# Moving the operands of TensorE's matmuls by multiples of 32 bytes in SBUF, in a two-block transformer kernel

## The chip, the cores and the metric

The kernel runs on one NeuronCore of one Trainium2 chip. The metric is the device time of one execution in microseconds.

## What is computed

Two transformer blocks, one after the other, on 256 tokens of width 2048, all in float32. Cut to the parts that carry the time:

```
# first block (S = 256 tokens)
mod  = silu(c) @ w_ada + b_ada                          # 2048 x 12288
h    = rms_norm(x) * (1 + scale_a) + shift_a
proj = h @ w_in                                         # 2048 x 5456
mix  = [differential attention, indexed sparse attention](proj)
x    = x + gate_a * rms_norm(mix @ w_o)                 # 2048 x 2048
h    = rms_norm(x) * (1 + scale_f) + shift_f
x    = x + gate_f * rms_norm((silu(h @ w_gate) * (h @ w_up)) @ w_down)   # 2048 x 5632, 5632 x 2048
# second block (16 meta tokens are put ahead: 272; from w_out_2 on 256 and two neighbours: 258)
proj = rmsnorm(h) @ w_in_2                              # 2048 x 3904
mix  = [neighbourhood attention, latent attention with w_q_up_2, w_kv_up_2](proj)
h    = h + mix @ w_out_2
h    = h + (silu(conv(rmsnorm(h) @ w_gate_2)) * (rmsnorm(h) @ w_up_2)) @ w_down_2
```

## The kernel before

All engines are programmed by hand, with semaphores; nothing schedules for them. SBUF is laid out by hand too: `place` hands out addresses one after the other from a cursor that starts at 2208 bytes in each partition.

**Weights.** Every weight matrix goes through the same pipe in units of 512 rows by (mostly) 512 columns, 1 MB. SyncE's queue loads a unit into one of four `raw` slots; ScalarE rounds it to `w_hi` (line 932), VectorE forms the remainder `w_lo` (line 1462); both have two slots, used in turn. A slot of 8192 bytes holds four row tiles of 128 rows, each of 512 columns (2048 bytes); one matmul loads 128 columns (512 bytes) of one of them as its stationary operand.

**Activations.** They are split in the same way: `x_hi` and `x_lo` hold 16 tiles of 128 features by 272 columns, 1088 bytes apart; `hid_hi` and `hid_lo` hold the hidden layer in 44 tiles of 256 columns, 1024 bytes apart.

**Products.** A product in float32 is made of three matmuls, lines 2115, 2116 and 2117: high weights by high activations, high by low, low by high, all three added up in one PSUM bank. `dense` walks over a unit: for each of its four column tiles `m`, over its four feature tiles `k`, three matmuls each, 48 in all, with no wait inside a unit once its first column tile has begun:

```
pe.matmul(out, wh[:, k, c], hi(k0 + k), start=a0, stop=False)
pe.matmul(out, wh[:, k, c], lo(k0 + k), start=False, stop=False)
ins = pe.matmul(out, wl_[:, k, c], hi(k0 + k), start=False, stop=z)
```

The weights are stationary, the activations move. The first block's projections by `w_in` go part by part: 512 features (a group of four feature tiles) against all 11 column blocks, then the next group; so a group meets both weight slots in turn. In `w_o`, `w_gate`, `w_up` and in the second block, the four groups follow each other within a column block, so that groups 0 and 2 always use one weight slot and groups 1 and 3 the other. The down projection of the first block (`down`) moves `hid_hi` and `hid_lo`. The down projection of the second block (`down2`, lines 2796 to 2798) turns the roles round: the hidden tiles are stationary and 512 columns of weights move. The last column block of `w_in` is 336 columns wide, so its row tiles lie 1344 bytes apart in the slot.

**Places modulo 256 bytes**, counted from the cursor's start. Both slots of `w_hi` and both of `w_lo` begin at 0, and every 128 columns in them too. Tile k of `x_hi` is at 64·k, tile k of `x_lo` at 64·k + 64, so both step through 0, 64, 128 and 192 and repeat every four tiles. All tiles of `hid_hi` are at 64, all of `hid_lo` at 128. In the 336 column block of `w_in`, row tile k of the weights is at 64·k.

Of the kernel before, what the change touches and what calls it, by code (L numbers as in the profile page):

```python
# [22 lines left out]
F32R = mybir.dt.float32r  # L23
# [4 lines left out]
P = 128  # L28
D = 2048
KT = D // P  # L30
S = 256
# [5 lines left out]
COLS = 512  # L37
UK = 4
RAW = 4
SPLIT = 2  # L40
# [110 lines left out]
def in1_unit(part, n):  # L151

    return 15 * part + n + (n // 2 + 1 if n < 8 else 4)


def in1_width(n):

    return PROJ1 - 10 * COLS if ORDER_IN1[n] == 10 else COLS
# [69 lines left out]
def program(nc, a):  # L228
    with ExitStack() as ctx:
# [1 line left out]
            return ctx.enter_context(nc.semaphore(name))  # L231


        cursor = [2208]

        def place(name, shape, dt=F32, at=None):
            size = 4 * int(np.prod(shape[1:]))
            if at is None:
                at, cursor[0] = cursor[0], (cursor[0] + size + 31) // 32 * 32
            return nc.alloc_sbuf_tensor_at(name, shape, dt, offset=at)  # L240
# [8 lines left out]

        raw = [place(f"raw{i}", [P, UK * COLS]) for i in range(RAW)]  # L250
        w_hi = [place(f"w_hi{i}", [P, UK * COLS], F32R) for i in range(SPLIT)]
        w_lo = [place(f"w_lo{i}", [P, UK * COLS], F32R) for i in range(SPLIT)]
        x_res = place("x_res", [P, KT, N2])
        x_hi_at = cursor[0]
        x_hi = place("x_hi", [P, KT, N2], F32R)
        cursor[0] += 64
        x_lo_at = cursor[0]
        x_lo = place("x_lo", [P, KT, N2], F32R)
        branch_f = place("branch_f", [P, KT, S], at=x_hi_at)
        xmeta = place("xmeta", [META, D], at=x_lo_at)  # L260
        arena = cursor[0]
        hid_hi = place("hid_hi", [P, FT, S], F32R)
        cursor[0] += 64
        hid_lo = place("hid_lo", [P, FT, S], F32R)
        arena_end = cursor[0]
        cst = place("cst", [P, C_WIDTH])
# [11 lines left out]
        gain = place("gain", [P, 2, KT])  # L278
# [141 lines left out]
        norms, at = {}, dict(sq=0, col=0, presum=0, norm=0, group=0, use=0, split=0)  # L420

        def norm(name, n, dim, groups, uses, split=False, presum=None, given=None, shared=None, direct=0,
                 column=False, own=None):

            norms[name] = dict(n=n, dim=dim, groups=groups, uses=uses, split=split, presum=presum, given=given,
                               shared=shared, direct=direct, column=column or presum is not None or given is not None,
                               own=own or n, first=dict(at))
            tiles = 0 if given is not None else sum(len(g) for g in groups) + (shared is not None)  # L430
            at["sq"] += direct if presum is not None else tiles
            at["col"] += 1 if presum is not None else tiles
            at["presum"] += 1 + tiles - direct if presum is not None else 0
            at["norm"] += 1
            at["group"] += len(groups) if uses else 0
            at["use"] += len(uses)
            at["split"] += len(uses) if split else 0
# [4 lines left out]
        def one(rows=P):  # L442
            return cst[0:rows, C_ONE:C_ONE + 1]
# [7 lines left out]
        kpe = proj2[0:64, T2_KPE, :]  # L451
        kpg = proj2[0:64, T2_CQ, :]
        norm("attn_pre", S, D, [[x_res[:, t, 0:S] for t in range(KT)]],
             [(0, x_res[:, t, 0:S], gain[:, 0, t:t + 1], x_hi[:, t, 0:S], x_lo[:, t, 0:S],
               mod[:, SH_A + t:SH_A + t + 1]) for t in range(KT)], True, given=x_sum)
        norm("diff", S, P, [[dout[:, h, :]] for h in range(8)],
             [(h, dout[:, h, :], lamv[:, 7:8], x_hi[:, h, 0:S], x_lo[:, h, 0:S], None) for h in range(8)], True)
# [1 line left out]
             [(0, branch_a[:, t, :], gain[:, 1, t:t + 1], branch_a[:, t, :]) for t in range(KT)], False,  # L459
             branch_a_ssq, direct=4)  # L460
        norm("ffn_pre", S, D, [[x_res[:, t, 0:S] for t in range(KT)]],
             [(0, x_res[:, t, 0:S], gain[:, 0, t:t + 1], x_hi[:, t, 0:S], x_lo[:, t, 0:S],
               mod[:, SH_F + t:SH_F + t + 1]) for t in range(KT)], True, column=True)
        norm("ffn_post", S, D, [[branch_f[:, t, :] for t in range(KT)]],
             [(0, branch_f[:, t, :], gain[:, 1, t:t + 1], branch_f[:, t, :]) for t in range(KT)], False,
# [43 lines left out]
        def in1_bank(u, m):  # L509

            return bank[(4 * u + m) % IN1_BANKS]
# [76 lines left out]
        K16 = [(4 * q, 4) for q in range(4)]  # L588
        K_O = K16[2:] + K16[:2]
        K44 = [(4 * q, 4) for q in range(8)] + [(32 + 3 * q, 3) for q in range(4)]  # L590
        FOUR = [P] * 4
        TAIL1 = [P, P, PROJ1 - 42 * P]
# [1483 lines left out]
        def _(pe):  # L2076

            d, t, up, ur = Count(), Count(), Count(), Count()
# [9 lines left out]
            def dense(units, rows, hi, lo, n, cols=None, width=COLS, step=1, last_unit=True, base=0, ready=None,  # L2088
# [38 lines left out]
                else:  # L2127
                    t.at += 4

            def xs(n):  # L2130
                return (lambda k: x_hi[:, k, 0:n]), (lambda k: x_lo[:, k, 0:n])

# [196 lines left out]
            for u in range(44):  # L2329
                part, n = divmod(u, 11)  # L2330
                if u == 0:
                    pe.wait_ge(tile_done, 4)
                    pe.wait_ge(bank_freed, 4)
                if n == 0 and part:
                    pe.wait_ge(n_lo, norms["attn_pre"]["first"]["split"] + 4 * part + 4)
                if n in (0, 2, 4, 6):
                    ada_quarter(ADA_IN1 + 2 * part, n // 2)
                ur.at = in1_unit(part, n)
                dense([K16[part]], TAIL1 if in1_width(n) < COLS else FOUR, *xs(S), S, width=in1_width(n),
                      banks=lambda m: in1_bank(u, m), lag=IN1_BANKS,  # L2340
                      tile_ready=None if u else "attn_pre")
                if n == 6:
                    ada_columns(ADA_IN1 + 2 * part)
                if n == 7:
                    s = ADA_IN1 + 2 * part + 1
                    pe.wait_ge(beside_used, 4 * part + 4)
                    pe.wait_ge(ada_copied, s)
                    for j in range(4):
                        ins = pe.matmul(bank[7][:, j:j + 1], acc_beside[:, P * j:P * j + P], one(), start=True,
                                        stop=True)  # L2350
                    ins.then_inc(ada_cols, 1)
                if part == 3 and n in (5, 7, 8, 10):
                    rotate_rows({5: 0, 7: 1, 8: 2, 10: 3}[n])
                if u == 23:
                    pe.wait_ge(vec_in, 16 * VEC_LOADS)
                    for j in range(3):
                        ins = pe.transpose(bank[6][:, P * j:P * j + P], packs[:, 1 + j, :], ident)
                    ins.then_inc(packs_turned, 1)
# [211 lines left out]
            def out1(i, ready=None, bank_ready=None):  # L2570
                dense(K_O, FOUR, *xs(S), S, step=2, ready=ready, bank_ready=bank_ready)
                ada_sum(i + ADA_OUT1)
# [21 lines left out]
            spread("ffn_pre")  # L2594

            def mlp1(i, tile_ready=None, ada_block=None):
                dense(K16, FOUR, *xs(S), S, tile_ready=tile_ready,
                      step=2 if ada_block is not None else (lambda j: 9 if j == 0 else 1) if tile_ready else 1)
                if ada_block is not None:
                    pe.wait_ge(up_freed, up.value(4))  # L2600
                    ada_sum(ada_block, bank[7])
                dense(K16, FOUR, *xs(S), S, base=4, bank7=None if ada_block is None else ada_block + 1)
            mlp1(0, "ffn_pre")
            loop(4, (8, 4, 12, 4), lambda i: mlp1(i + 1, ada_block=i + ADA_MLP1))
            loop(6, (8, 4, 8, 4), lambda i: mlp1(i + 5))
# [227 lines left out]
```

## Time and profile before

| what | value |
|---|---|
| median of 3 runs | 2583.48 us |
| lowest, highest | 2576.24, 2583.70 us |
| the profiled execution, its own time | 2583.03 us |
| span of the profiled execution | 2581.2 us |
| granted TensorE clock, mean over the span | 0.979 of full speed |

All rows come from the profiled execution. Its time is 1.8 us more than its span, which runs from the first to the last instruction. PE is TensorE's matmuls, PEld its weight loads, DVE VectorE, ACT ScalarE, POOL GpSimd. Matmuls overlap in the profile, each with the one behind it, so the time that a matmul takes from the stream is read from start to start and not from its duration.

### The profile page before, as it was taken

The page shows a single profiled execution, that of the slowest core. Times are in us where ns is not written, and L with a number is a line of the kernel's source. Part 1 is how long each engine was busy: PE and PEld are TensorE (multiplying, and loading weights), DVE is VectorE, ACT ScalarE, POOL GpSimd, SP SyncE. Part 2 cuts the span into 40 slices and gives each one's busy share as a digit, 9 for nine tenths or more (in the row PEclk, how much of TensorE's full clock was granted, in tenths as well). Part 3 has the DMA queues.
Part 4 walks back from the last instruction along what each step waited for, and adds up shares of the span by engine and source line. Part 5 has one row for each costly group of instructions (what it writes and reads, how often), then busy time and mean ns, then how long its engine had stood idle before and what let it go on. Part 6 is the DMA issues. An engine that isn't in the chain of part 4 may idle for free.

```text
span 2581.2 us, 45664 instructions
## 1 busy us (share of the span) xinstructions
PE 2475.4 (96%) x18966; PEld 2296.1 (89%) x18966; DVE 1439.2 (56%) x1918; ACT 1032.2 (40%) x1332; POOL 292.0 (11%) x372
## 2 busy tenths in 40 slices
PE   6999988989999999999989998999999999999999
PEld 4999847979999999999979997778899999998877
DVE  3687657966674444444455555655655555554443
ACT  3533244344434343333334335443444444443332
POOL 5000122410100000011113002103000000000000
PEclk8999989989999999999989999999999999999999
DMA  9887864977786555555554451324455555554553
GB/s 353 290 288 268 286 211 168 337 271 237 249 294 200 184 185 189 178 185 186 179 146 149 139 160 54 126 71 131 132 188 185 179 179 179 180 185 169 193 202 131
DMA packets 263858, 504.18 MB, mean 195 GB/s; under 512 B 17152, under 2 KB 26283, under 8 KB 263467
## 3 DMA queue, kind: packets, MB, share of 16 engines
q1 hardware_dynamic: 257899, 494.97, 57.3%
q10 hardware_dynamic: 5840, 7.52, 0.9%
q8 instruction: 87, 1.43, 0.2%
q14 instruction: 32, 0.26, 0.0%
HBM read 498.04 MB, written 2.10 MB: 194 GB/s over the span
## 4 chain that ended last, share of the span: by engine, by line
PE 78%; DVE 8%; ACT 4%; issue 4%; DMA 3%; SPq 1%; ACTq 1%; POOL 1%; DVEq 0%; POOLq 0%
PE bank L2115 21%; PE bank L2117 20%; PE bank L2116 20%; ACT w_hi L932 3%; DVE w_lo L1462 3%; PE bank L2798 3%; PE bank L2796 3%; PE bank L2797 3%; PE bank L2150 1%; DMA raw<-in_w_in 1%; DVE ada_acc L1490 1%; DVE tmp L1596 1%; SPq L643 1%; PE bank L2259 1%; DMA staged<-in_w_ada 1%
## 5 line engine op out<-in xcount | busy, mean ns | idle before, releaser
L1462 DVE TENSOR_TENSOR w_lo<-raw,w_hi 128x2048 fp32r<-128x2048 f32 (+3 forms) x386 | 862.7, 2235 | 937.6 <-ACT w_hi L932 937.3
L2115 PE MATMUL bank<-x_hi,w_hi 128*128 128x256 f32 (+2 forms) x4608 | 1316.6, 286 | 37.1 <-DVE w_lo L1462 20.3
L2117 PE MATMUL bank<-x_hi,w_lo 128*128 128x256 f32 (+2 forms) x4608 | 1306.4, 283 | 0.0
L2116 PE MATMUL bank<-x_lo,w_hi 128*128 128x256 f32 (+2 forms) x4608 | 1300.7, 282 | 0.0
L932 ACT ACTIVATE w_hi<-raw 128x2048 fp32r<-128x2048 f32 (+3 forms) x386 | 718.7, 1862 | 1027.7 <-PE bank L2117 745.3
L2115 PEld LDWEIGHTS bank<-x_hi,w_hi 128*128 128x128 f32 x4608 | 872.2, 189 | 74.7 <-issue 41.3
L2116 PEld LDWEIGHTS bank<-x_lo,w_hi 128*128 128x128 f32 x4608 | 872.0, 189 | 1.2 <-issue 1.2
L2117 PEld LDWEIGHTS bank<-x_hi,w_lo 128*128 128x128 f32 x4608 | 871.8, 189 | 0.0
L2117 PE MATMUL bank<-hid_hi,w_lo 128*128 128x256 f32 x704 | 198.5, 282 | 0.0
L2115 PE MATMUL bank<-hid_hi,w_hi 128*128 128x256 f32 x704 | 196.8, 280 | 0.9 <-DVE w_lo L1462 0.9
L2116 PE MATMUL bank<-hid_lo,w_hi 128*128 128x256 f32 x704 | 197.1, 280 | 0.0
L797 POOL TENSOR_TENSOR hid_lo<-gpad,hid_hi 128x256 f32 x88 | 61.0, 726 | 996.4 <-ACT hid_hi L1417 503.2
L2796 PE MATMUL bank<-w_hi,hid_hi 128*128 128x512 f32 x352 | 138.4, 393 | 2.1 <-DVE gpad L2057 1.4
L2798 PE MATMUL bank<-w_lo,hid_hi 128*128 128x512 f32 x352 | 140.0, 398 | 0.0
L2797 PE MATMUL bank<-w_hi,hid_lo 128*128 128x512 f32 x352 | 138.0, 392 | 0.0
L2115 PEld LDWEIGHTS bank<-hid_hi,w_hi 128*128 128x128 f32 x704 | 133.7, 190 | 1.5 <-issue 1.5
L2116 PEld LDWEIGHTS bank<-hid_lo,w_hi 128*128 128x128 f32 x704 | 132.2, 188 | 0.0
L2117 PEld LDWEIGHTS bank<-hid_hi,w_lo 128*128 128x128 f32 x704 | 131.7, 187 | 0.0
L1490 DVE SCALAR_TENSOR_TENSOR ada_acc<-raw,csilu,ada_acc 128x512 f32<-128x512 f32 x120 | 97.2, 810 | 3.8 <-DMA raw<-in_w_ada 0.4
L2796 PEld LDWEIGHTS bank<-w_hi,hid_hi 128*128 128x128 f32 x352 | 66.2, 188 | 17.7 <-DVE w_lo L1462 2.0
L2797 PEld LDWEIGHTS bank<-w_hi,hid_lo 128*128 128x128 f32 x352 | 66.2, 188 | 16.2
L2798 PEld LDWEIGHTS bank<-w_lo,hid_hi 128*128 128x128 f32 x352 | 66.1, 188 | 14.3
(337 smaller groups left out, 1662.0 us busy)
## 6 DMA issues: line engine op xcount, KB each, us to landing
raw<-in_w_gate SPq DMA_DIRECT2D x88, 1024.0 KB, 5.2
raw<-in_w_up SPq DMA_DIRECT2D x88, 1024.0 KB, 5.2
raw<-in_w_ada SPq DMA_DIRECT2D x72, 1024.0 KB, 6.5
raw<-in_w_in SPq DMA_DIRECT2D x68, 1024.0 KB, 5.5
raw<-in_w_down SPq DMA_DIRECT2D x64, 1024.0 KB, 5.0
raw<-in_w_down SPq DMA_DIRECT2D x32, 768.0 KB, 4.3
beside<-in_w_ada SPq DMA_DIRECT2D x16, 1024.0 KB, 7.7
raw<-in_w_o SPq DMA_DIRECT2D x16, 1024.0 KB, 6.5
```

Source lines behind the costliest of these rows:

```text
L643: sp.dma_start(staged[4 * s + q][:, :].rearrange("p (k c) -> p k c", k=nk), src).then_inc(staged_in[4 * s + q], 16)
L797: pool.tensor_tensor(lo, gpad[:, m, 0:S], hi, ALU.subtract).then_inc(hid_low, 1)
L932: act.activation(w_hi[ps][:, 0:width], raw[slot][:, 0:width], ACT.Copy).then_inc(hi_ready, 1)
L1462: dve.tensor_tensor(w_lo[ps][:, 0:width], raw[slot][:, 0:width], w_hi[ps][:, 0:width], ALU.subtract).then_inc(raw_free[slot], 1)
L1490: ins = dve.scalar_tensor_tensor(ada_acc[:, :], w, s, ada_acc[:, :], ALU.mult, ALU.add)
L1596: dve.scalar_tensor_tensor(dst, src, gcol, spread_row(name, g, rows, n["n"]), ALU.mult, ALU.mult).then_inc(n_app, 1)
L2115: pe.matmul(out, wh[:, k, c], hi(k0 + k), start=a0, stop=False)
L2116: pe.matmul(out, wh[:, k, c], lo(k0 + k), start=False, stop=False)
L2117: ins = pe.matmul(out, wl_[:, k, c], hi(k0 + k), start=False, stop=z)
L2796: pe.matmul(out, hi, wh[:, k, :], start=j == 0 and k == 0, stop=False)
L2797: pe.matmul(out, lo, wh[:, k, :], start=False, stop=False)
L2798: ins = pe.matmul(out, hi, wl_[:, k, :], start=False, stop=j == 11 and k == nk - 1)
```

## The change

It moves data in SBUF and leaves the instructions, their number, their order and their waits as they are.

- The second slot of `w_lo` begins 64 bytes later: its place is 64 where it was 0. What lies behind it up to `x_hi` moves by 64 too: `x_hi` is now at 64·k + 64. The gap of 64 bytes ahead of `x_lo` goes, so `x_lo` stays where it was, at 64·k + 64, the place of `x_hi`.
- The first block's normalized input no longer uses tiles 1088 bytes apart. In the same memory, `xin_hi` and `xin_lo` (for `w_in`) and `xff_hi` and `xff_lo` (for `w_gate` and `w_up`) have tiles 1024 bytes apart, with a step at each group of four, so that the four tiles of a group share one place.
- The gap of 64 bytes ahead of `hid_lo` goes: its tiles are at 64, as those of `hid_hi`. What lies behind `hid_lo` (constants, scratch) moves 64 bytes down.

Places modulo 256 of the moving tiles, high and low, by group of four feature tiles:

| stream | before | after |
|---|---|---|
| `w_in` | 64k and 64k+64 | (64, 128), (128, 192), (192, 0), (64, 0) |
| `w_gate`, `w_up` | 64k and 64k+64 | (32, 32), (32, 32), (32, 96), (0, 128) |
| `w_down` | 64 and 128 | 64 and 64 |
| `w_o`, second block | 64k and 64k+64 | 64k+64 and 64k+64 |

```diff
-        cursor = [2208]
+        first = 2208
+        cursor = [first]
...
-        w_lo = [place(f"w_lo{i}", [P, UK * COLS], F32R) for i in range(SPLIT)]
+        w_lo = []
+        for i, gap in enumerate((0, 64)):
+            cursor[0] += gap
+            w_lo.append(place(f"w_lo{i}", [P, UK * COLS], F32R))
         x_res = place("x_res", [P, KT, N2])
         x_hi_at = cursor[0]
         x_hi = place("x_hi", [P, KT, N2], F32R)
-        cursor[0] += 64
         x_lo_at = cursor[0]
         x_lo = place("x_lo", [P, KT, N2], F32R)
+
+        def spaced(name, phases):
+
+            tiles = []
+            for part, start in enumerate((x_hi_at, x_lo_at)):
+                tiles.append([place(f"{name}{part}_{k}", [P, S], F32R, at=start + 4 * S * k + 256 * (k // 4) +
+                                    (phases[k // 4][part] - (start - first)) % 256) for k in range(KT)])
+            return tiles
+        xin_hi, xin_lo = spaced("xin", [(64, 128), (128, 192), (192, 0), (64, 0)])
+        xff_hi, xff_lo = spaced("xff", [(32, 32), (32, 32), (32, 96), (0, 128)])
...
         hid_hi = place("hid_hi", [P, FT, S], F32R)
-        cursor[0] += 64
+        cursor[0] += 0
         hid_lo = place("hid_lo", [P, FT, S], F32R)
...
-             [(0, x_res[:, t, 0:S], gain[:, 0, t:t + 1], x_hi[:, t, 0:S], x_lo[:, t, 0:S],
+             [(0, x_res[:, t, 0:S], gain[:, 0, t:t + 1], xin_hi[t][:, :], xin_lo[t][:, :],
...
-             [(0, x_res[:, t, 0:S], gain[:, 0, t:t + 1], x_hi[:, t, 0:S], x_lo[:, t, 0:S],
+             [(0, x_res[:, t, 0:S], gain[:, 0, t:t + 1], xff_hi[t][:, :], xff_lo[t][:, :],
...
+            def tiles(hi, lo):
+
+                return (lambda k: hi[k][:, :]), (lambda k: lo[k][:, :])
...
-                dense([K16[part]], TAIL1 if in1_width(n) < COLS else FOUR, *xs(S), S, width=in1_width(n),
+                dense([K16[part]], TAIL1 if in1_width(n) < COLS else FOUR, *tiles(xin_hi, xin_lo), S, width=in1_width(n),
...
-                dense(K16, FOUR, *xs(S), S, tile_ready=tile_ready,
+                dense(K16, FOUR, *tiles(xff_hi, xff_lo), S, tile_ready=tile_ready,
...
-                dense(K16, FOUR, *xs(S), S, base=4, bank7=None if ada_block is None else ada_block + 1)
+                dense(K16, FOUR, *tiles(xff_hi, xff_lo), S, base=4, bank7=None if ada_block is None else ada_block + 1)
```

## Rows read from the trace of the kernel before

**Rows 1.** The page: span, and TensorE's busy time.

```profile
span 2581.2 us, 45664 instructions
...
PE 2475.4 (96%) x18966; PEld 2296.1 (89%) x18966; DVE 1439.2 (56%) x1918; ACT 1032.2 (40%) x1332; POOL 292.0 (11%) x372
```

**Rows 2.** Stretches of w_in, w_gate/w_up, w_gate_2/w_up_2, w_down_2: busy (count), clock, DMA share, GB/s.

```profile
43.00:323.00 280.00, 274.94 (x2258) 257.72 (x2259) 203.42 (x278) 107.32 (x119) 26.55 (x25) 0.99 0.82 287
...
556.00:1068.00 512.00, 505.15 (x4260) 500.92 (x4261) 278.55 (x226) 206.87 (x194) 30.00 (x41) 1.00 0.64 212
...
1812.00:2327.00 515.00, 509.37 (x4224) 505.04 (x4224) 287.14 (x334) 220.72 (x275) 26.34 (x40) 1.00 0.55 177
2328.00:2578.00 250.00, 248.69 (x1088) 201.26 (x1088) 103.92 (x57) 87.98 (x58) 2.62 (x4) 1.00 0.51 175
```

**Rows 3.** Groups of TensorE's matmuls by line and shape, whole span: count, busy, mean ns.

```profile
L2115 PE MATMUL bank<-x_hi,w_hi 128*128 128x256 f32 x3040 | 859.2, 283 | 23.1 <-DVE w_lo L1462 16.3 <-DVE x_lo L1584 6.4
...
L2115 PE MATMUL bank<-x_hi,w_hi 128*128 128x258 f32 x960 | 275.9, 287 | 9.7 <-DVE x_lo L1582 4.5 <-DVE w_lo L1462 4.0 <-DVE x_res L2010 0.9
...
L2115 PE MATMUL bank<-hid_hi,w_hi 128*128 128x256 f32 x704 | 196.8, 280 | 0.9 <-DVE w_lo L1462 0.9
L2115 PE MATMUL bank<-x_hi,w_hi 128*128 128x272 f32 x544 | 162.7, 299 | 4.3 <-DVE x_lo L1582 3.3 <-ACT proj L1360 1.0
...
L2796 PE MATMUL bank<-w_hi,hid_hi 128*128 128x512 f32 x352 | 138.4, 393 | 2.1 <-DVE gpad L2057 1.4 <-DVE w_lo L1462 0.7
```

**Rows 4.** Timeline, w_up: first matmul of two column tiles, 12 apart (start, duration).

```profile
826.61 0.28 PE L2115 MATMUL bank<-x_hi,w_hi 128*128 128x256 f32 x1
...
828.01 0.28 PE L2115 MATMUL bank<-x_hi,w_hi 128*128 128x256 f32 x1
```

**Rows 5.** Timeline, w_gate_2: first matmul of two column tiles, 12 apart.

```profile
2056.79 0.28 PE L2115 MATMUL bank<-x_hi,w_hi 128*128 128x258 f32 x1
...
2058.23 0.28 PE L2115 MATMUL bank<-x_hi,w_hi 128*128 128x258 f32 x1
```

**Rows 6.** Timeline, w_q_up_2, a slow stretch: two matmuls six apart.

```profile
1602.30 0.43 PE L2115 MATMUL bank<-x_hi,w_hi 128*64 128x272 f32 x1
...
1603.66 0.43 PE L2115 MATMUL bank<-x_hi,w_hi 128*128 128x272 f32 x1
```

**Rows 7.** Instructions of each product line, 826.9 to 829.4 us (w_up): duration ns min/median/max.

```profile
L2115 PE MATMUL bank<-x_hi,w_hi x7: 276/277/279, 827.0 to 829.1; 128*128 128x256 f32 x7
...
L2116 PE MATMUL bank<-x_lo,w_hi x8: 276/279/280, 826.7 to 829.2; 128*128 128x256 f32 x8
...
L2117 PE MATMUL bank<-x_hi,w_lo x8: 278/281/283, 826.8 to 829.3; 128*128 128x256 f32 x8
```

**Rows 8.** The same view, 1212.9 to 1215.4 us (w_down).

```profile
L2115 PE MATMUL bank<-hid_hi,w_hi x8: 279/279/279, 1212.8 to 1215.3; 128*128 128x256 f32 x8
...
L2116 PE MATMUL bank<-hid_lo,w_hi x7: 280/280/280, 1213.0 to 1215.1; 128*128 128x256 f32 x7
...
L2117 PE MATMUL bank<-hid_hi,w_lo x8: 282/282/282, 1212.7 to 1215.2; 128*128 128x256 f32 x8
```

**Rows 9.** Timeline, w_down: first matmul of two groups of four tiles, 12 apart.

```profile
1212.84 0.28 PE L2115 MATMUL bank<-hid_hi,w_hi 128*128 128x256 f32 x1
...
1214.25 0.28 PE L2115 MATMUL bank<-hid_hi,w_hi 128*128 128x256 f32 x1
```

**Rows 10.** Timeline, w_in, a 336 column block: 12 matmuls of its second column tile.

```profile
114.37 0.28 PE L2115 MATMUL bank<-x_hi,w_hi 128*128 128x256 f32 x1
...
115.80 0.28 PE L2115 MATMUL bank<-x_hi,w_hi 128*80 128x256 f32 x1
```

**Rows 11.** Groups, 556 to 1068 us (w_gate, w_up): VectorE's and ScalarE's splits.

```profile
L1462 DVE TENSOR_TENSOR w_lo<-raw,w_hi 128x2048 fp32r<-128x2048 f32 x88 | 201.6, 2291 | 225.1 <-ACT w_hi L932 225.1
...
L932 ACT ACTIVATE w_hi<-raw 128x2048 fp32r<-128x2048 f32 x88 | 168.6, 1915 | 232.9 <-PE bank L2117 191.6 <-DMA raw<-in_w_gate 23.0 <-DMA raw<-in_w_up 17.1
```

## The prediction, made before the changed kernel was run

> **What bounds the kernel now.** I read the page first, then the stretches of the large products, then TensorE's groups by shape, and last the timeline inside one unit.
>
> The page says TensorE: busy 2475.4 of 2581.2 us [rows 1]. The stretches say that this holds where the change acts: in w_gate/w_up PE is busy 505.15 of 512 us, in w_gate_2/w_up_2 509.37 of 515, in w_down_2 248.69 of 250, at a granted clock of 1.00 of 2.4 GHz [rows 2]. Waits between units are small, so what counts is the distance from one matmul's start to the next within a unit. Nothing is waited for there; any time beyond the columns themselves is TensorE's own.
>
> That distance is not the plain one. Twelve starts of w_up cover 1.40 us, 116.7 ns each [rows 4]; 256 columns at 2.4 GHz are 106.7. In w_gate_2 twelve cover 1.44 us, 120.0 ns for 258 columns, where 107.5 would do [rows 5]. At the lower clock the excess is gone: six matmuls of 272 columns take 1.36 us, 226.7 ns each, exactly 272 columns at 1.2 GHz [rows 6]. So at full clock some 10 ns of every matmul are lost, and only where TensorE reads twice as fast.
>
> Does the loss depend on addresses? The rows say so twice. First, by tile: in w_up, where the moving tiles step through four places, instructions of one shape last 276 to 283 ns [rows 7]; in w_down, where every high tile stands at one place and every low tile at one, all of a line last the same to the nanosecond (279, 280, 282) [rows 8]. Second, by weights: in the 336 column block the weights step through the places too, the moving tiles are those of any other block, and twelve starts cover 1.43 us, 119.2 ns each [rows 10]. Moving the weights alone is worth 2.5 ns a matmul, there to the worse.
>
> **A rule against this change.** The Trainium skill says that TensorE has two independent SBUF read ports, one for the moving operand and one for the weight load, and that loading the next weights takes no read bandwidth from the running matmul (TensorE: Matmul & The Clock Gate, Part 2: What happens when you issue a matmul). By that rule addresses of the two operands cannot matter, and the sum below would be zero. The 336 column block [rows 10] and the durations by place [rows 7, 8] disagree with it; it stays as the first rival.
>
> **The change, part by part.** No instruction, DMA or wait is added, removed or reordered, so there is nothing to cost but the distance between starts. I price it by the spread of durations of one shape. Duration and distance go together: w_down's three lines add to 841 ns [rows 8], 4 more than w_up's medians, and three of its starts cover 1.41/4 = 0.3525 us against 0.350, 2.5 ns more [rows 4, 9]. The cheapest of each of the three lines in w_up add to 276 + 276 + 278 = 830 ns, the medians to 277 + 279 + 281 = 837, the dearest to 279 + 280 + 283 = 842 [rows 7]. Per matmul the cheapest places are therefore worth 7/3 = 2.3 ns less than the median, the dearest 5/3 = 1.7 ns more. Which place is cheap when the low weights of one slot have moved as well, no row shows; so every term has a bound on each side. The lower bound is not nothing, since the spread allows more, and a loss is not excluded.
>
> - *w_gate and w_up.* 11 blocks by 2 matrices by 4 units by 48 are 4224 matmuls; the stretch holds 4260 with the small ones [rows 2]. Each group now stays at one place in one weight slot, so all of a group can sit at a cheap place instead of passing through four. Bounds: 4224 x 1.7 = +7.2 us and 4224 x -2.3 = -9.7 us. I take the cheap end, because here high, low and group can each have a place of their own; this is a choice and the rows do not force it.
> - *w_in.* 40 full units of 48 and 4 of 36 are 2064. Groups 0 to 2 keep low 64 behind high, as before and as w_down has it, and w_down's twelve take 1.41 us [rows 9] against 1.40 [rows 4]: holding that relation at a fixed place gains nothing by itself. The DMA share is 0.82 in this stretch, so part of a gain would be waited away [rows 2]. I take half: 2064 x -1.15 = -2.4 us; bounds -4.7 and +3.5.
> - *w_down.* 704 x 3 = 2112 [rows 3]. Its three durations add to 841 [rows 8]; the cheapest in w_up to 830, 3.7 ns less a matmul. High and low at one place, and low weights moved in one slot, is a relation that no row shows. I take half: 2112 x -1.85 = -3.9 us; bounds -7.8 and +3.6 (at 1.7 ns).
> - *w_o, second block.* x_hi moves onto the place of x_lo. That is 768 matmuls of w_o, 960 x 3 = 2880 of 258 columns, about 544 x 3 = 1632 of 272 [rows 3], and 2112 of w_up_2: 7392. Half the units have their low weights moved. All places still step, so I take zero; bounds 7392 x -2.3 = -17.0 and 7392 x 1.7 = +12.6 us.
> - *w_down_2.* 352 x 3 = 1056, with the hidden tiles stationary [rows 3]. Zero; bounds -2.4 and +1.8.
> - *Everything behind hid_lo* moves 64 bytes. Of 18966 matmuls [rows 1] 3 x 5600 are products of the shapes shown [rows 3] and 192 products with narrower weights; that leaves 1974 small ones; at 1.7 ns that is 3.4 us either way. I take zero.
>
> Sum: -9.7 - 2.4 - 3.9 = -16.0 us on the profiled execution's 2583.03: **2567 us**. That execution is 0.5 us under the median of the runs, so nothing is corrected.
>
> A faster stream must still be fed. A unit of 48 at 114.4 ns takes 5.5 us; ScalarE's and VectorE's splits of a unit take 1.915 and 2.291 us, one behind the other 4.2 us, with two slots [rows 11]. That cover holds; if it were gone, the first matmul of each unit would wait for w_lo, as it already does for 16.3 us in all [rows 3].
>
> **The rivals.**
>
> 1. *Addresses do nothing.* The ports are independent and the differences between places cancel over a unit, because the moving operand passes all places anyway in 1024 bytes. For it: w_down with fixed places (1.41) is within 0.01 us of w_up with stepping ones (1.40) [rows 4, 9]. Against it: the 336 column block. Time 2583.
> 2. *The fixed places are the dear ones.* Place: w_gate/w_up and w_in, 4224 + 2064 = 6288 matmuls. If groups at one place settle to the rhythm of the 336 column block, each costs 119.2 - 116.7 = 2.5 ns more: +15.7 us, 2599. It decides as soon as those 6288 are slower by 1.2 ns (7.7 us). For it: the only row in which the weights' places moved is the slower one [rows 10], and w_down, the only stream at fixed places, is not faster. Against it: 830 and 842 in one unit show that cheap places exist.
> 3. *Given back in the second block.* The first block gains 16 and the 6624 matmuls of the second block's stepping streams (7392 less w_o's 768) land on dear pairs, since x_hi and x_lo now meet the same place: 6624 x 1.7 = +11.3 us, 2578. Nothing excludes it; it needs all pairs to be dear at once, where the steps spread them.
> 4. *Cheap everywhere.* -9.7 - 4.7 - 7.8 - 17.0 - 2.4 = -41.6 us, 2541. It needs the second block to gain from places that still step.
>
> **How the numbers follow.** A measurement of this kernel tells about 0.3% from no change, 7.7 us. Forecast (2553 to 2575): 0.50. Rival 1: 0.13. Rival 2: 0.17. Rival 3: 0.12, which I split in halves between faster and same. Rival 4: 0.08. So faster 0.50 + 0.08 + 0.06 = 0.64, same 0.13 + 0.06 = 0.19, slower 0.17. The range runs from near rival 4 to half of rival 2: 2540 to 2591, with about 0.06 left out below and 0.10 above.
>
> **What the profile after would show.** In w_gate/w_up, twelve starts from one column tile to the next cover 1.37 us, not 1.40, and the durations within a group are constant line by line, as in w_down today: that alone shows that place sets them. In w_down twelve starts cover 1.39 us. In w_gate_2 they stay at 1.44. Instruction counts, DMA volume and the waits of line 2115 stay as they are. If w_gate/w_up's twelve are constant inside a group but at 1.41 or more, the mechanism was right and the place chosen dear (rival 2); if they still read 1.40 in all groups, rival 1. The prediction is wrong above all if the second block, which I put at zero, moves by more than 8 us either way.

## The result and the profile after

The changed kernel takes 2588.8 us (median of 9 runs, 2586.85 to 2593.92) against 2582.98 us for the kernel before on the same chip (9 runs): 1.003 times as long, interval 1.0022 to 1.0039. That is 5.8 us more: a small loss, but a real one, since the two sets of nine runs do not overlap (the slowest before is 2584.33). Forecast were 2567 us. The range (2540 to 2591) holds the time; the sign of the forecast is wrong.

The page of the changed kernel, as [rows 1]:

```profile
span 2586.4 us, 45664 instructions
PE 2477.0 (96%) x18966; PEld 2298.3 (89%) x18966; DVE 1440.9 (56%) x1918; ACT 1032.8 (40%) x1332; POOL 292.1 (11%) x372
```

No instruction came or went. The waits did not move either: the first product line waits 26 times for the low weights, 20.8 us in all, where it waited 27 times and 21.2 us. These are stretches of the changed kernel (w_in; w_gate/w_up; w_down; w_gate_2/w_up_2; w_down_2), the columns as in [rows 2]:

```profile
42.00:324.00 282.00, 277.48 (x2258) 260.10 (x2259) 204.25 (x277) 107.35 (x119) 28.05 (x26) 0.98 0.82 287
556.60:1071.00 514.40, 507.74 (x4259) 503.30 (x4260) 278.13 (x225) 207.09 (x194) 29.41 (x41) 1.00 0.63 211
1070.70:1321.40 250.70, 249.79 (x2130) 249.06 (x2129) 102.99 (x50) 92.56 (x71) 29.50 (x29) 1.00 0.51 173
1814.00:2330.00 516.00, 510.51 (x4224) 506.54 (x4224) 287.11 (x334) 220.64 (x275) 26.37 (x40) 0.99 0.55 177
2331.00:2583.00 252.00, 251.09 (x1088) 201.22 (x1088) 103.76 (x55) 87.82 (x58) 2.62 (x4) 1.00 0.51 173
```

TensorE is as busy as before, its granted clock is the same to 0.01 in each stretch (0.982 over the whole span, 0.979 before), and it takes longer for the same matmuls. The table has the length of each stage, from the start of its first product to the start of its last, and the mean distance from start to start of neighbouring matmuls inside a unit, without pauses and without the matmuls at the lower clock. Both are worked out from the timelines of one profiled execution of each kernel:

```
stage            length us        start to start ns
                 before  after    before   after
w_in             279.6   281.6    117.3    118.3
w_o              106.0   106.4    117.0    117.6
w_gate / w_up    511.3   514.0    117.0 / 116.8   117.5 / 117.5
w_down           251.6   250.6    117.8    117.3
second w_in      212.9   213.2    125.2    125.8
w_gate_2/w_up_2  514.5   515.6    120.0 / 117.8   120.3 / 117.9
w_down_2         249.0   251.3    231.1    233.5
```

These seven add to +7.8 us. The span grew by 5.2, so 2.6 us came back outside them: 1.1 ahead of the first product, which starts at 42.1 us where it started at 43.2, and the rest in small parts between the stages. Nearly all is rate: w_gate and w_up are 2112 matmuls each, at 0.54 and 0.74 ns more make 2.7 us, w_in's 2064 at 1.0 ns make 2.0 us, and w_down_2's 1056 at 2.39 ns make 2.5 us.

Inside the units of the changed kernel, first matmuls 12 apart, in this order: w_up, as [rows 4]; w_down, block 0, the slot that was not shifted; w_down, block 1, the same slot and places; w_gate_2, as [rows 5]; w_down_2.

```profile
826.95 0.28 PE L2128 MATMUL bank<-xff,w_hi 128*128 128x256 f32 x1
828.36 0.28 PE L2128 MATMUL bank<-xff,w_hi 128*128 128x256 f32 x1
...
1095.27 0.28 PE L2128 MATMUL bank<-hid_hi,w_hi 128*128 128x256 f32 x1
1096.62 0.28 PE L2128 MATMUL bank<-hid_hi,w_hi 128*128 128x256 f32 x1
...
1156.63 0.28 PE L2128 MATMUL bank<-hid_hi,w_hi 128*128 128x256 f32 x1
1158.05 0.28 PE L2128 MATMUL bank<-hid_hi,w_hi 128*128 128x256 f32 x1
...
2059.00 0.28 PE L2128 MATMUL bank<-x_hi,w_hi 128*128 128x258 f32 x1
2060.45 0.28 PE L2128 MATMUL bank<-x_hi,w_hi 128*128 128x258 f32 x1
...
2476.01 0.40 PE L2813 MATMUL bank<-w_hi,hid_hi 128*128 128x512 f32 x1
2478.81 0.39 PE L2813 MATMUL bank<-w_hi,hid_hi 128*128 128x512 f32 x1
```

w_up's twelve cover 1.41 us, not the forecast 1.37. w_down has both: 1.35 in block 0, 1.42 in block 1, at the same addresses. w_down_2's twelve take 2.80 us; in the kernel before they took 2.77:

```profile
2471.83 0.39 PE L2796 MATMUL bank<-w_hi,hid_hi 128*128 128x512 f32 x1
...
2474.60 0.39 PE L2796 MATMUL bank<-w_hi,hid_hi 128*128 128x512 f32 x1
```

Durations in the changed kernel (min/median/max), as [rows 7]: w_up, whose group now stays at one place; then w_down's first line in block 0 and in block 1:

```profile
L2128 PE MATMUL bank<-xff,w_hi x7: 278/279/280, 826.9 to 829.1; 128*128 128x256 f32 x7
L2129 PE MATMUL bank<-xff,w_hi x8: 278/279/281, 826.7 to 829.2; 128*128 128x256 f32 x8
L2130 PE MATMUL bank<-xff,w_lo x8: 278/280/282, 826.8 to 829.3; 128*128 128x256 f32 x8
...
L2128 PE MATMUL bank<-hid_hi,w_hi x16: 276/276/276, 1093.9 to 1099.0; 128*128 128x256 f32 x16
...
L2128 PE MATMUL bank<-hid_hi,w_hi x16: 280/280/280, 1156.6 to 1161.9; 128*128 128x256 f32 x16
```

w_up still shows 278 to 282 at a fixed place. In w_down one place has 276 in one block and 280 in another. So a duration belongs to the rhythm that the whole stream is in, and not to the place alone.

The trace of the kernel before shows this already. In w_up's blocks 0 to 9 nearly all units average 116.6 ns, in block 10, another pass of the loop body of blocks 5 to 9 at the same places, 117.8. Twelve starts there take 1.42 us where [rows 4], from block 5, has 1.40:

```profile
1053.43 0.28 PE L2115 MATMUL bank<-x_hi,w_hi 128*128 128x256 f32 x1
...
1054.85 0.28 PE L2115 MATMUL bank<-x_hi,w_hi 128*128 128x256 f32 x1
```

### The profile page after: what moved, and what is told of

It is laid out like the page before. It is cut to its first block, busy times and chain, and to the rows that moved or that the text cites. A ratio compares the mean times of both kernels' runs of the same rounds, so it can differ in the third digit from the quotient of the medians.

```text
span 2586.4 us, 45664 instructions
## 1 busy us (share of the span) xinstructions
PE 2477.0 (96%) x18966; PEld 2298.3 (89%) x18966; DVE 1440.9 (56%) x1918; ACT 1032.8 (40%) x1332; POOL 292.1 (11%) x372
## 4 chain that ended last, share of the span: by engine, by line
PE 78%; DVE 8%; ACT 5%; issue 4%; DMA 3%; SPq 1%; ACTq 1%; POOL 1%; DVEq 0%; POOLq 0%
PE bank L2128 21%; PE bank L2130 20%; PE bank L2129 20%; ACT w_hi L945 3%; DVE w_lo L1475 3%; PE bank L2813 3%; PE bank L2815 3%; PE bank L2814 3%; DMA raw<-in_w_in 2%; PE bank L2167 1%; DVE tmp L1609 1%; SPq L656 1%; DVE ada_acc L1503 1%; PE bank L2276 1%; DMA raw<-in_w_gate 1%
## 5 line engine op out<-in xcount | busy, mean ns | idle before, releaser
L2128 PE MATMUL bank<-x_hi,w_hi 128*128 128x256 f32 (+2 forms) x2512 | 726.2, 289 | 21.6 <-DVE w_lo L1475 11.8
L2129 PE MATMUL bank<-x_lo,w_hi 128*128 128x256 f32 (+2 forms) x2512 | 716.3, 285 | 0.0
L2130 PE MATMUL bank<-x_hi,w_lo 128*128 128x256 f32 (+2 forms) x2512 | 714.9, 285 | 0.0
L2128 PEld LDWEIGHTS bank<-x_hi,w_hi 128*128 128x128 f32 x2512 | 476.2, 190 | 37.6 <-issue 21.9
L2129 PEld LDWEIGHTS bank<-x_lo,w_hi 128*128 128x128 f32 x2512 | 477.6, 190 | 0.7 <-issue 0.7
L2130 PEld LDWEIGHTS bank<-x_hi,w_lo 128*128 128x128 f32 x2512 | 477.5, 190 | 0.0
L2128 PE MATMUL bank<-xff,w_hi 128*128 128x256 f32 x1408 | 397.4, 282 | 8.5 <-DVE w_lo L1475 4.1
L2130 PE MATMUL bank<-xff,w_lo 128*128 128x256 f32 x1408 | 395.2, 281 | 0.0
L2129 PE MATMUL bank<-xff,w_hi 128*128 128x256 f32 x1408 | 393.7, 280 | 0.0
L2128 PEld LDWEIGHTS bank<-xff,w_hi 128*128 128x128 f32 x1408 | 266.4, 189 | 13.2 <-DVE w_lo L1475 5.8
L2129 PEld LDWEIGHTS bank<-xff,w_hi 128*128 128x128 f32 x1408 | 265.0, 188 | 0.0
L2128 PE MATMUL bank<-xin,w_hi 128*128 128x256 f32 (+1 forms) x688 | 198.5, 288 | 5.4 <-DVE w_lo L1475 3.9
L2129 PE MATMUL bank<-xin,w_hi 128*128 128x256 f32 (+1 forms) x688 | 195.2, 284 | 0.0
```

## The experiments

Two theories stood against each other. **A**: an address relation allows several steady rhythms (near 113.3, 116.7 and 117.8 ns from start to start), and how a stretch is entered decides which one it falls into. **B**: each relation has one fixed price. Unless a run is called a single one, ratios are against runs of the kernel before on the same chip; they are the recorded ones and can differ a little from the quotient of the two medians. "Unit means" are start to start distances averaged over one unit, without pauses, from the timeline of the one profiled execution of that run. How far one profile can be trusted is seen in stages that a run leaves alone: w_down takes 251.59 to 251.61 us in the kernel before, gap, stay and stay_again; w_gate and w_up, at their old places in hid, average 117.1 ns there and 116.9 in the kernel before.

**One part of the change at a time, in the kernel before.** *slot*: only the second low slot is shifted.

```diff
-        w_lo = [place(f"w_lo{i}", [P, UK * COLS], F32R) for i in range(SPLIT)]
+        for i, gap in enumerate((0, 64)):
+            cursor[0] += gap
+            w_lo.append(place(f"w_lo{i}", [P, UK * COLS], F32R))
+        cursor[0] += 192
```

So that the moving tiles keep their places modulo 256, 192 more bytes are added behind the slots, and three small tiles stand there.

> The kernel before with the second slot of the low weights 64 bytes later and every moving tile at its old place (three small scratch tensors lie in the room behind the slot). Theory A, rhythms: the distance between starts follows from the relation of the three places, and for one relation the stream can run in more than one steady rhythm (113.3, 116.7, 117.8 ns are seen); which one it takes depends on the state in which a unit begins. So also units in slot 0, whose places are untouched, may change: w_gate/w_up slot 0 between 116.7 and 117.8. Theory B, a fixed price for each set of places: units in slot 0 keep 116.8 in w_gate/w_up and 117.8 in w_down to 0.1 ns, and only slot 1 differs. If the shifted slot is what made the changed kernel slower, 2586 to 2589; if not, 2580 to 2584.

*hid*: only the gap between hid_hi and hid_lo goes.

```diff
         hid_hi = place("hid_hi", [P, FT, S], F32R)
-        cursor[0] += 64
         hid_lo = place("hid_lo", [P, FT, S], F32R)
```

> The kernel before with the gap ahead of the low hidden tiles taken out, nothing else. All units of w_down are then in the relation in which the changed kernel's slot 0 units ran at 113.3 ns five times and at 117.8 nineteen times. Theory A: the 48 units run at 113.3 or at 117.8 and hardly mix, since no unit differs from the next: w_down 0 to 9 us shorter, total 2574 to 2583. Theory B: every unit takes the mean price 116.9: 1.9 us shorter. In w_down_2 both weight slots have the hidden tiles at one place: if this is what cost the changed kernel 2.4 us there, those 2.4 us show here.

*gap*: only x_hi moves onto the place of x_lo.

```diff
+        cursor[0] += 64
         x_hi_at = cursor[0]
         x_hi = place("x_hi", [P, KT, N2], F32R)
-        cursor[0] += 64
         x_lo_at = cursor[0]
```

> The kernel before with the high activation tiles 64 bytes later, on the place of the low ones, nothing else. w_o, w_in_2 and w_up_2 should then show what they show in the changed kernel without the slot's shift: w_o 118.3, w_in_2 126.1, w_up_2 118.2, w_gate_2 119.8, together some 2.5 us more than before; theory B says so to 0.1 ns, theory A lets w_o and w_up_2 differ by 1 ns since they are entered otherwise. w_down stays at 117.8.

Measured: slot 2589.72 us against 2582.94, ratio 1.0023 (1.0011 to 1.0036). hid 2585.28, ratio 1.0015 (1.0004 to 1.0025). gap, a single run, 2596.08 against a single 2583.99. No part by itself gains: slot and hid cost, each beyond its interval, and gap's one run lies above every run of the kernel before on any chip. Not all of gap's 12 us is address: its profile has 4.1 us in w_gate/w_up and 0.5 in w_gate_2/w_up_2, and some 8 us ahead of w_gate, where its clock was lower for longer (0.976 over the span against 0.979) and the rates of w_in and w_o explain only some 2.5. In hid's profile the two stages that it touches cancel, w_down by -2.1 us and w_down_2 by +2.2, so its loss is not located. Twelve starts apart, in slot: w_up in the slot that was not shifted, then in the shifted one.

```profile
827.44 0.28 PE L2120 MATMUL bank<-x_hi,w_hi 128*128 128x256 f32 x1
828.84 0.28 PE L2120 MATMUL bank<-x_hi,w_hi 128*128 128x256 f32 x1
...
833.07 0.28 PE L2120 MATMUL bank<-x_hi,w_hi 128*128 128x256 f32 x1
834.49 0.28 PE L2120 MATMUL bank<-x_hi,w_hi 128*128 128x256 f32 x1
```

The shifted slot is the slower one, 1.42 us against 1.40; over all of w_up 118.0 ns against 117.4, and in w_gate_2 the shifted slot takes 121.3 against 120.0 before. But units in the slot that was not touched got slower too, w_up from 116.8 to 117.4: unit by unit they average 117.0, or 117.7, nearly as their neighbours in the shifted slot (117.9 and 118.1). B has no room for that.

In hid, twelve starts apart in w_down's block 0, and in block 2:

```profile
1100.71 0.28 PE L2114 MATMUL bank<-hid_hi,w_hi 128*128 128x256 f32 x1
1102.07 0.28 PE L2114 MATMUL bank<-hid_hi,w_hi 128*128 128x256 f32 x1
...
1225.58 0.28 PE L2114 MATMUL bank<-hid_hi,w_hi 128*128 128x256 f32 x1
1227.00 0.28 PE L2114 MATMUL bank<-hid_hi,w_hi 128*128 128x256 f32 x1
```

1.36 against 1.42 us at one relation. Unit means: 117.8 in the first unit of block 0, then 113.3 in all eleven others, some 54 us on end; then 117.8 in all of blocks 1 to 3. This is the plainest row for A. hid also settles w_down_2: 233.3 ns, as in the changed kernel, against 231.1 before and in gap. So nearly all of w_down_2's loss comes from hid_hi and hid_lo, its stationary operands, at one place. (The shifted low weights cost it 0.8 ns by themselves, 232.0 in slot, and 0.2 on top of the other in the changed kernel.) In gap, the stepping streams of 256 columns are slower: w_gate/w_up 118.3 ns and 515.4 us, w_up_2 118.2 against 117.8. w_gate_2 is not, at 119.8 against 120.0. For the second block gap was a test that B passed: w_o, the second w_in, w_gate_2 and w_up_2 read there what they read in noslot (below), which gives them the same places, to 0.1 ns.

**The changed kernel with less in it.** *noslot* leaves the low weights' shift out (its 64 bytes stand behind both slots, so that all else stays). *one* moreover puts all moving tiles of w_in, w_gate and w_up at the place at which w_down's stand.

```diff
-            cursor[0] += gap
             w_lo.append(place(f"w_lo{i}", [P, UK * COLS], F32R))
+            cursor[0] += gap
...
+        xin_hi, xin_lo = spaced("xin", [(64, 64)] * 4)
+        xff_hi, xff_lo = spaced("xff", [(64, 64)] * 4)
```

> The changed kernel with the second slot of the low weights back at its old place and all else as changed (the 64 bytes lie behind the slot). Theory A: slot 0 units of w_gate/w_up need not stay at the changed kernel's 116.8 and 117.9, since they are entered from other units; total open, 2575 to 2590. Theory B: slot 0 units stay as in the changed kernel; slot 1 units go back to the price of the old slot. If the shifted slot is the cause of the loss, 2580 to 2584; if the places of the moving tiles are, 2588.

> All moving tiles of w_in, w_gate, w_up and w_down at one place (64), high and low alike, both weight slots at 0: one relation for every unit of 256 columns in those stages. Theory A: a rhythm once entered stays until the next pause, so units run at 113.3 or at 117.8: w_gate and w_up at 113.3 would be 14 us shorter, w_in up to 8, w_down up to 9; at 117.8 they are 4 us longer. Theory B: one price for all units, 116.9 as the mean of the changed kernel's slot 0 in w_down: within 2 us of before.

Measured: noslot 2588.0 us, ratio 1.0012 (1.0000 to 1.0023), at the edge of no change; one 2587.0, ratio 1.0016 (1.0005 to 1.0026). In noslot w_down is at 117.8 ns in all 48 units: the five fast units of the changed kernel are gone, though hid, with the same relation, had eleven. In one, units read 117.8 or 113.3 and little else; here w_up's block 9 and block 10, passes of one loop body over the same addresses:

```profile
1012.07 0.28 PE L2128 MATMUL bank<-xff,w_hi 128*128 128x256 f32 x1
1013.48 0.28 PE L2128 MATMUL bank<-xff,w_hi 128*128 128x256 f32 x1
...
1056.50 0.28 PE L2128 MATMUL bank<-xff,w_hi 128*128 128x256 f32 x1
1057.86 0.28 PE L2128 MATMUL bank<-xff,w_hi 128*128 128x256 f32 x1
```

**Other places.** *scan* holds high and low together, at 0, 32, 96, 128 for w_in's groups and 160, 192, 224, 0 for those of w_gate and w_up; *scan2* keeps them apart. Both have noslot's low weights and hidden tiles.

```diff
+        # scan
+        xin_hi, xin_lo = spaced("xin", [(0, 0), (32, 32), (96, 96), (128, 128)])
+        xff_hi, xff_lo = spaced("xff", [(160, 160), (192, 192), (224, 224), (0, 0)])
+        # scan2
+        xin_hi, xin_lo = spaced("xin", [(0, 128), (64, 192), (128, 0), (192, 64)])
+        xff_hi, xff_lo = spaced("xff", [(0, 64), (128, 192), (192, 0), (0, 192)])
```

> High and low tiles of a group at one place, low weights not shifted, and another place for each group: w_in 0, 32, 96, 128; w_gate and w_up 160, 192, 224, 0. Theory A (a relation allows a few rhythms, the entry picks one): the units read 113.3 or 117.8, perhaps other steady values at other places, and the same group need not read the same in each block. Theory B (a fixed price of the places): each group has one value in all blocks, and they differ from group to group by up to the 5 ns seen between durations.

> The same with high and low tiles at different fixed places: w_in (0,128), (64,192), (128,0), (192,64), so low two steps behind high; w_gate and w_up (0,64), (128,192), (192,0), (0,192), one step behind or ahead. Theory A: values repeat in steps (116.7, 117.8 and their like), none keeps 113.3, since the three matmuls of a triple no longer meet the same relation. Theory B: one of the eight pairs is clearly cheap in all its units.

Single runs: scan 2591.23 us, scan2 2593.38, before 2583.99. In scan, w_in at place 0, then at place 32:

```profile
77.78 0.28 PE L2128 MATMUL bank<-xin,w_hi 128*128 128x256 f32 x1
79.22 0.28 PE L2128 MATMUL bank<-xin,w_hi 128*128 128x256 f32 x1
...
145.54 0.28 PE L2128 MATMUL bank<-xin,w_hi 128*128 128x256 f32 x1
146.94 0.28 PE L2128 MATMUL bank<-xin,w_hi 128*128 128x256 f32 x1
```

1.44 against 1.40 us: place does matter. Most unit means: 0 gives 120.0, 32 116.7, 96 120.0, 128 118.7, 224 118.2, mostly one value for each place, as B has it; 160 gives 117.4 or 118.7, and 192 gives 113.3 or 117.8, by block. What decides at 192 can be seen here: in all eleven blocks of w_up the unit at 192 settles at 113.3 behind a unit at 160 that read 117.4, and reads 117.8 behind one that read 118.7. In scan2 no group has units at 113.3: most stand at 117.8, w_up's at (0, 64) at 117.8 or 120.0 by block, and its units at (128, 192) at 121.1 in all blocks. In all the traces, the 113.3 ns rhythm is seen where high and low stand together at 64 or at 192 and the low weights are not shifted, and nowhere else.

**Pushing the stream.** *split* is one with a matmul cut in two by columns in most units: at the second of a unit's row tiles one of the three products computes its first columns as a matmul of its own, ahead of the rest. *push* has w_in at 32, w_gate and w_up at 64, the hidden tiles without a gap, x_hi and x_lo at their old places, and one cut in w_up's unit 0 and one in w_down's unit 1.

```diff
+                            if split and m == 0 and k == 1 and split[j]:
+                                which, f_ = split[j]
+                                f[which] = f_
+                                pe.matmul(out[:, 0:f_], (wh, wh, wl_)[which][:, k, c], ...
-                            pe.matmul(out, wh[:, k, c], hi(k0 + k), start=a0, stop=False)
+                            pe.matmul(out[:, f[0]:n], wh[:, k, c], hi(k0 + k)[:, f[0]:n], start=a0, stop=False)
```

> One relation for all units of w_gate, w_up and w_down, as in the run with one place for all moving tiles, and in nearly every unit one matmul of the first column tile cut in two by columns (the products stay the same): w_gate units cut after 16, 16, 16, 8 columns, w_up after 240, w_down after 128, 64, 32 and 192, each time another of the three matmuls. Theory A: a cut is a push that can throw the stream from one rhythm into the other; some cuts lead to 113.3 in the rest of the unit whatever came before, others to 117.8, and a unit without a cut keeps what it was given. The rest of a unit after a good cut is 45 x 4.4 = 0.2 us shorter. Theory B: a cut costs its own time and the rest of every unit stays at one value.

> As the run before this one, but w_gate and w_up at 64 and the gap ahead of the low hidden tiles taken out, so that one relation holds through both stages, and one matmul cut in two (240 and 16 columns) once in each block of w_up, in its first unit, and once in each block of w_down, in its second. Theory A: the cut in w_up leads to 113.3 as it did in ten of eleven blocks, and without the later cuts the rhythm stays at 113.3 to the end of w_up and perhaps through w_gate up to a pause: 6 to 13 us less; in w_down 113.3 after the cut if the push meets the same state, up to 9 us less, and w_down_2 2.4 us more. Theory B: the cuts cost 15 x 0.1 us and all units read 117.8: 2587.

split, a single run, took 2600.07 us. After the cut behind 240 columns, w_up's unit 0 ran at 113.3 ns in 10 of 11 blocks; here its twelve, then those of unit 1, which had a cut of its own:

```profile
829.09 0.28 PE L2134 MATMUL bank<-xff,w_hi 128*128 128x256 f32 x1
830.45 0.28 PE L2134 MATMUL bank<-xff,w_hi 128*128 128x256 f32 x1
...
834.73 0.28 PE L2134 MATMUL bank<-xff,w_hi 128*128 128x256 f32 x1
836.14 0.28 PE L2134 MATMUL bank<-xff,w_hi 128*128 128x256 f32 x1
```

1.36, then 1.41. A cut can throw the stream from one rhythm to the other, either way. But none of the cuts in w_gate (8 or 16 columns) and w_down (32 to 192) led to 113.3, and push spoils the hope of a rule: 2580.42 us against 2582.99, ratio 0.9990 (0.9982 to 0.9999), w_up fast in blocks 1, 2, 8 and 9 of 11 only. Its w_down, block 1 and block 2, passes of one loop body with the same cut:

```profile
1162.39 0.28 PE L2134 MATMUL bank<-hid_hi,w_hi 128*128 128x256 f32 x1
1163.80 0.28 PE L2134 MATMUL bank<-hid_hi,w_hi 128*128 128x256 f32 x1
...
1224.23 0.28 PE L2134 MATMUL bank<-hid_hi,w_hi 128*128 128x256 f32 x1
1225.59 0.28 PE L2134 MATMUL bank<-hid_hi,w_hi 128*128 128x256 f32 x1
```

**A better version.** *stay* keeps the places before of x_hi, x_lo, hid_hi, hid_lo and the low weights, and puts w_in's tiles at 32 and those of w_gate and w_up at 192. *stay_again* is the same kernel, a single run on another chip. *hid192* puts the hidden tiles at 192 as well, without a gap.

```diff
+        xin_hi, xin_lo = spaced("xin", [(32, 32)] * 4)
+        xff_hi, xff_lo = spaced("xff", [(192, 192)] * 4)
...
+        cursor[0] += 128
         arena = cursor[0]
         hid_hi = place("hid_hi", [P, FT, S], F32R)
-        cursor[0] += 64
```

(The last two edits are those of hid192.)

> The kernel before, with x_hi, x_lo and hid at their old places and the low weights not shifted; only w_in's tiles at 32 and w_gate's and w_up's at 192, high and low alike, in all four groups (the places at which the run with eight places read 116.6 to 116.9 in w_in and 113.3 to 117.8 in w_gate and w_up). Stages that are not touched read as before: w_down 117.8, w_in_2 125.2, w_gate_2 120.0, w_down_2 231.1. Theory A: units of w_gate and w_up run at 113.3 to 114 or at 117.7, in stretches between pauses; all fast would be 13 us under before, all slow 3 us above; w_in at 116.7, 1 us less. Theory B: all units at the mean of that group there, 115.1: 8 us under before, 2575.

> The same kernel as the run with w_in at 32 and w_gate and w_up at 192, profiled once more. Theory A: the same units with the same instructions and places read 113.3 in other places than in the first profile, since the pauses at the beginnings of blocks differ by some ns from execution to execution; w_gate's and w_up's mean anywhere from 113.5 to 117.7. Theory B: unit by unit the same values as in the first profile.

> As that kernel, and the hidden tiles of the first block's down projection at 192 too, high and low alike. Theory A: w_down's units read 113.3 or 117.7 in stretches of a block, 0 to 9 us less than there; w_down_2, whose stationary tiles move from 64 and 128 to 192 and 192, 2.4 us more as in every run with its two tiles at one place. Total 2572 to 2582. Theory B: w_down at one value, and w_down_2 at its old 231.1 if the relation at 64 was what made it dear.

Measured: stay 2578.98 us against 2582.99, ratio 0.9983 (0.9974 to 0.9992); its profile shows one of its faster runs, 2573.99. stay_again 2569.74 against a median of 2580.75. hid192 2568.6 against 2580.75, ratio 0.9946 (0.9931 to 0.9960). It beats both kernels: 0.5% under the kernel before.

Unit means of w_gate's four units and w_up's four, blocks 5 to 8, which are passes of one loop body over the same addresses:

```
block   stay                                     stay_again
5       117.8 x4 | 117.8 x4                      117.8 x4 | 117.8 x4
6       117.8 x4 | 117.8 x4                      117.8 113.3 113.3 113.3 | 113.3 x4
7       117.8 113.3 113.3 113.3 | 113.3 x4       113.3 x4 | 113.3 x4
8       113.3 x4 | 113.3 x4                      113.3 x4 | 113.3 x4
```

w_up, block 6, first in stay, then in stay_again:

```profile
868.92 0.28 PE L2128 MATMUL bank<-xff,w_hi 128*128 128x256 f32 x1
870.34 0.28 PE L2128 MATMUL bank<-xff,w_hi 128*128 128x256 f32 x1
```

```profile
866.07 0.28 PE L2128 MATMUL bank<-xff,w_hi 128*128 128x256 f32 x1
867.43 0.28 PE L2128 MATMUL bank<-xff,w_hi 128*128 128x256 f32 x1
```

The same program, the same unit, 1.42 and 1.36 us. Most units agree between the two profiles. Whether the chip or the execution made block 6 differ, one profile of each can't tell.

When the rhythm changes can be told more sharply than by units: it changes at pauses. Take the streams that keep one relation through a stage (w_gate/w_up in stay, stay_again, hid192 and one; w_down in hid, one, noslot, hid192, scan and scan2) and call it a pause when a matmul starts more than 124 ns after the one before. Between two pauses lie 89 stretches of 47 matmuls or more, up to 623 in 73 us, through 13 units and their splits and transfers. None of them holds both rhythms; every change falls at a pause. But the pause does not decide by its length alone: in w_down, at the same places in hid and noslot, both come from 117.8 into the pause ahead of the second unit, 838 ns from start to start in hid and 841 in noslot, and hid leaves it at 113.3, noslot at 117.8.

hid192, w_down's block 1, then w_down_2:

```profile
1156.54 0.28 PE L2129 MATMUL bank<-hid_hi,w_hi 128*128 128x256 f32 x1
1157.90 0.28 PE L2129 MATMUL bank<-hid_hi,w_hi 128*128 128x256 f32 x1
...
2462.04 0.39 PE L2814 MATMUL bank<-w_hi,hid_hi 128*128 128x512 f32 x1
2464.79 0.39 PE L2814 MATMUL bank<-w_hi,hid_hi 128*128 128x512 f32 x1
```

w_down runs at 113.3 ns in blocks 0 and 1 (but for the very first unit) and at 117.8 in 2 and 3; the stage takes 247.3 us against 251.6. w_down_2 takes 2.75 us for twelve, 229.0 ns a matmul and 246.9 us; I had expected the loss of hid there, since the two hidden tiles share a place again. They do, and it is a gain: 233.3 ns at 64 and 64, 231.1 at 64 and 128, 229.0 at 192 and 192.

## Why the prediction was wrong

- **The step that failed** is the term of w_gate and w_up: "I take the cheap end, because here high, low and group can each have a place of their own". Forecast were -9.7 us, measured +2.7. Behind it stands the price: I took the cheapest durations inside a stepping unit (276, 276, 278) for the price of some place, which a tile standing there would keep. They are not: in the kernel before, block 10 of w_up already had another rate at the same places. w_up at a fixed place still shows 278 to 282, and w_down shows 276 and 280 at one place. A duration is read off the rhythm of the whole stream and can't be carried over tile by tile.
- **w_in**: -2.4 forecast, +2.0 measured, inside its bounds. Group 1, at (128, 192), went from 116.9 to 119.5 ns; the other three rose by 0.3 to 0.6.
- **w_down**: -3.9 forecast, -1.0 measured. Five of 48 units fell into 113.3 ns, 4.5 ns under the others and more than the 3.7 ns that I had put down as the limit; the others stayed at 117.8. All units there would have made 2112 x 4.5 = 9.5 us, beyond the bound of -7.8.
- **w_down_2**: zero forecast, bounds -2.4 and +1.8, measured +2.3: outside. I had seen that hid_hi and hid_lo become its stationary operands, but priced them by a spread of moving tiles, in matmuls of 256 columns.
- **w_o and the second block**: zero forecast, and small: w_o +0.4, the second w_in +0.3, w_gate_2/w_up_2 +1.1. In w_gate_2 the shifted slot is the one that pays (121.0 ns against 119.8 in the other). What I had called the chief danger of the forecast, a move of over 8 us there, did not come.
- **The rivals.** Rival 2 came nearest in kind: fixed places settled to a dearer rhythm in both large first-block stages, 6288 matmuls by 0.75 ns on average, +4.7 us. It did not reach the 1.2 ns a matmul from which I let it decide, and the rest of the loss is w_down_2's. Its price was read too high: the 2.5 ns set twelve matmuls of the narrow block against w_up, while all of that block reads 118.3 ns against 116.6 to 117.2 in the other blocks of its own group of w_in. Rival 1, that addresses do nothing, is out: scan's 1.44 against 1.40 us differ in the moving tiles' place alone, and slot, which moves one slot of weights alone, is slower. That the time could not depend on addresses was my inference ahead of the sum from what the Trainium skill says of two independent read ports (TensorE: Matmul & The Clock Gate, Part 2: What happens when you issue a matmul); these two runs disagree with it, though no run here looks at the ports themselves.
- **What held**: no change in counts or waits, and the mechanism, that the places of the two operands act on the rate at full clock. What did not hold is that the rate has one value for each set of places.

Of the theories, B fell in slot (units in the untouched slot changed) and in hid, one, push and stay (two rhythms at one relation in one execution). A holds as far as it goes, though at most places only one rhythm was seen. What stays open: which condition at a pause picks the rhythm, what inside TensorE makes it, and whether the distance between the operands counts or the place of each, since no run moved both by the same amount. The cuts of push were meant to settle that and did not, and so hid192's gain is partly a matter of which blocks happen to fall into 113.3 ns.

## What to carry to other kernels

Where TensorE is busy without a wait and a matmul still takes more than its columns, the places of the two operands (here counted modulo 256; no run tried another period) are worth some 2 to 6% of that stream: 113.3 to 120.0 ns in w_in to w_down, 229.0 to 233.5 in w_down_2. Price a place by whole units from start to start, over several blocks and more than one execution, never by the durations of single instructions, and try each tile in both its roles, moving and stationary. Here high and low tiles together at 192 was the best of those tried, and together at the weights' own place 0 among the worst.

## What was not expected of the hardware

A steady stream of identical matmuls has more than one rhythm. At one set of addresses it ran at 113.3 ns for eleven units on end in hid and at 117.8 in the next 36, at a granted clock of 1.00 throughout. It changed at pauses only, where no matmul was cut; one cut matmul could throw it either way. In the fast rhythm all three products last 276 ns, in the slow one 279 to 282 [rows 8]. And the same program showed different rhythms in the same block in two profiles (117.8 and 113.3 in block 6). That may be part of why ten runs of stay spread from 2573.33 to 2582.49 us; it was only argued.
